# Fused decoder step: queries before keys, 120 decode ticks in pairs within the projection units, and ScalarE's copy ahead of its exponential

## The chip, the cores and the metric

The kernel runs on one core of a Trainium2 chip. The metric is the device time of one execution in microseconds (us). Five engines work beside each other, each on its own instruction stream in program order and held to the others by semaphores: TensorE (PE; its weight loads are PEld), VectorE (DVE), ScalarE (ACT), GpSimd (POOL) and SyncE (SP), which issues most transfers.

## What is computed

One inference step of a two-layer decoder for a prompt of 1024 rows and 8 decode sequences of 8 rows: 1088 rows in all, 1024 features. After a convolution layer the second layer projects shared keys, values, queries and a gate, and both row sets attend to keys, the decode rows to 4096 cached ones as well:

```python
def shared_kv(x, kv_norm, kv_w, k_norm, f_bias):
    proj = rms_norm(x, kv_norm) @ kv_w
    k = rms_norm(proj[..., :E_B] by head, k_norm)      # v and fl follow
    logf = jax.nn.log_sigmoid(fl + f_bias)
def fox_attend(q, k, v, cq, ck, q_pos, k_pos):
    s = q @ k.T * HEAD_DIM ** -0.5 + (cq - ck)         # causal mask
    return softmax(s) @ v
def fox_layer(x, attend, norm_g, w_q, q_norm, w_out):
    qz = rms_norm(x, norm_g) @ w_q
    o = attend(rms_norm(qz[..., :E_B] by head, q_norm))
    return (o * jax.nn.silu(qz[..., E_B:])) @ w_out
```

## The kernel before

**Units.** A unit is one 128x1024 block of weights against all rows: `main` issues 8 steps k of 9 matmuls (lines 693 to 695; each weight and each row is split in a high and a low part). ACT copies the next unit's weights (`hi`, L945), POOL makes their low part (`lo`, L1308). The units of the second layer stand in the order K (8), Q (8), V (8), Z (8, the gate); DVE takes each result out of PSUM (`scaled`, L1760), and `main` of the next Q, K or V unit waits for that, since these use the same three banks. Keys and queries are normed by head: column sums on PE, square root on ACT, a reciprocal and a product on DVE.

**Decode ticks.** The decode attention is 8 sequences b of `T_B` = 36 ticks r, numbered i = 36 b + r, in one order on PE, ACT and DVE. In r 0 to 15 a tick scores the queries against one half group: two 512 KB pages of cached keys (L760; L757 adds the forget bias at even r) into PSUM bank 4, which ACT copies to SBUF after odd r (`scores_out`) and DVE reduces (`group_max`). At r 16 ACT begins the exponentials; from r 17 PE transposes the probabilities (L803), ACT copies them (L1201), and r 18 to 33 multiply two pages of cached values each (L816). Ticks 16, 17, 34 and 35 read no page. SP loads pages into a ring of 4 half groups (`pages`) as PE gives them back, and into one of 8 from half group `H_UNITS` on. `SPOTS` spreads the first `T_UNITS` = 72 ticks over the units one at a time: 4 in each of V2 to V7, 6 in each Z unit.

**Prompt attention.** Four ticks follow the units, then 64 items of one head pair and one query block of 1 to 8 key blocks, in the order 1, 8, 2, 7, 3, 6, 4, 5 (`ticks_of` puts the other 212 ticks between their steps: 4 in 27 items, 3 in 36). In item q PE computes the scores of q, then transposes the probabilities of item q-1 (L883, one head after the other, with ticks around), then multiplies them with the values (L895). ACT, for each head: the ticks' work, the exponential of item q (L1247), the copy of the transposes of q-1 (L1257). The exponential of q writes where the transposes of q-1 read, and the next item's scores overwrite the banks that the exponentials of q read:

```python
                for hl in range(2):
                    for i in ticks_of[q][hl]:
                        decode_tick(i)
                    prompt_exp(2 * q + hl)
                    if q > 0:
                        prompt_evac(2 * q - 2 + hl)
```

The output projection and a last gated embedding follow.

Of the kernel before, what the change touches and what calls it, by code (L numbers as in the profile page):

```python
# [30 lines left out]
P = 128  # L31
# [27 lines left out]
U_CONV, U_OUT, U_PLE, U_F, U_K, U_Q, U_V, U_Z, U_W, U_TAIL = 0, 48, 64, 72, 73, 81, 89, 97, 105, 113  # L59
# [20 lines left out]
def build(nc, xT, pT, wA, wO, wP, wB, wW, cw, est, cst, fcon, bcon, ck, cv, clf, ptab,  # L80
# [10 lines left out]
    with ExitStack() as ctx:  # L91
# [20 lines left out]
        PS = ctx.enter_context(nc.psum_tensor("PS", [P, 8, 512], F32))  # L112
        CHAIN = PS[:, 5:8, :].rearrange("p a n -> p (a n)")[:, 0:R]
# [40 lines left out]
        def ple_tiles(l, x, at_split, at_rest):  # L154
# [28 lines left out]
        RS3 = m("RS3", [P, R])  # L183
        FL = m("FL", [P, R])
# [25 lines left out]

        M4 = Map(at_c + 5 * GP * D)("M4", [P, B_N - B_M4])
# [66 lines left out]
                             "dec_o_t", "dec_o_done"))  # L278
        s_oz, s_y = sem("oz"), sem("x3")
# [63 lines left out]
        def wb(u):  # L343

            if u == U_F:
                return 2 * PAIRS
            if u < U_Q:
                return u - U_K
            if u < U_V:
                return 2 * PAIRS + 1 + u - U_Q  # L350
            return PAIRS + u - U_V if u < U_Z else 3 * PAIRS + 1 + u - U_Z

        def gain_of(u):
            return C_KN if u < U_Q or U_V <= u < U_Z else C_BN
# [5 lines left out]

        def unit_ticks(u):

            if u < U_V + 2:
                return 0, 0
            return (4 * (u - U_V - 2), 4) if u < U_Z else (24 + 6 * (u - U_Z), 6)
# [50 lines left out]
        def _(sp):  # L416
# [70 lines left out]
            def store_normed(p):  # L487

                sp.wait_ge(s_kn, p + 1)
                sp.dma_start(kT[p] if p < PAIRS else qT[p - PAIRS], KN[:]).then_inc(s_kst, 16)  # L490

# [36 lines left out]
            for u in range(U_F, U_V):  # L528
# [4 lines left out]
                if u == U_K + 4:  # L533
                    forget_store()
                if u == U_K + 5:
                    forget_compact()
                if u >= U_K + 5:
                    store_normed(u - U_K - 5)
                if u == U_K + 7:
                    sp.wait_ge(s_xs, 16)  # L540
                    sp.wait_ge(s_gl, KD)
                    pages(0)
                    pages(1)
                if u == U_K + 9:
                    pages(2)
                    pages(3)
                if u == U_K + 10:
                    forget_logs()
                if u == U_K + 11:
                    forget_back()  # L550
            for p in range(U_V - U_K - 5, 2 * PAIRS):
                store_normed(p)
# [54 lines left out]
        def _(pe):  # L607
# [71 lines left out]
            def main(u, st):  # L679
# [3 lines left out]
                for k in range(KD):  # L683
# [14 lines left out]
                    i = tick_after(u, k)  # L698
                    if i is not None:
# [3 lines left out]
            def norm(p):  # L703

                pe.wait_ge(s_sq3, p + 1)
                atleast(pe, s_rs, p)
                colsum(pe, 0, SQ3, w=BONES).then_inc(s_n, 1)

            def transposes(m):

                pe.wait_ge(*((s_rs, 2 * PAIRS) if m == 0 else (s_vr, m)))
# [17 lines left out]
            def decode_side(i, ev):  # L729

                b, r = i // T_B, i % T_B
                if r == 3 and b > 0:
# [3 lines left out]
                if r == 1:  # L736
# [6 lines left out]
            def decode_scores(b, t, x):  # L743

                h = 2 * (16 * b + t) + x
                if x == 0:
# [3 lines left out]
                    else:  # L750
                        pe.wait_ge(s_sc, 9 * b + (1 if t == 1 else t + 1))
                    if h == 0:
                        pe.wait_ge(s_qd, 2 * PAIRS)
# [10 lines left out]
            def new_scores(b, ev):  # L764
# [3 lines left out]
                if b == 0:  # L768
                    pe.wait_ge(s_fwd, 48)
                out = PS[:, 6, 0:RS]  # L770
# [17 lines left out]
            def new_transpose(b, ev):  # L788
# [5 lines left out]
                atleast(pe, s_os, b)  # L794
# [1317 lines left out]
```

## Time and profile before

| | |
|---|---|
| median of 3 runs | 2466.84 us (2466.4 to 2471.3) |
| the profiled execution | 2464.94 us, span 2463.1 us |
| busy in the span | PE 91%, PEld 78%, DVE 53%, ACT 38%, POOL 44% |
| read from and written to memory | 386.81 and 43.87 MB |

The profile is of one execution; the span runs from its first to its last instruction. Busy shares are averages over stages with different limits. A stretch of the span is named by its start and end in us.

### The profile page before, as it was taken

What the parts mean: (1) busy time and instruction counts of PE and PEld (TensorE: products, weight loads), DVE (VectorE), ACT (ScalarE), POOL (GpSimd) and SP (SyncE); (2) the same over time, 40 slices, a digit from 0 to 9 for tenths busy, and PEclk for the clock granted to TensorE, in tenths of its full rate; (3) what the DMA queues carried; (4) which work ended last, traced back from release to release, by engine and by line L of the source; (5) the groups of instructions that cost most, each with busy time, mean ns of one, the idle gap of its engine ahead of it and who ended that gap; (6) DMA issues with size and microseconds to landing.
All of it is one profiled execution on the core that took longest, in us unless ns stands there. A gap on an engine that the chain in (4) does not pass through costs nothing.

```text
span 2463.1 us, 46974 instructions
## 1 busy us (share of the span) xinstructions
PE 2230.6 (91%) x16540; PEld 1914.5 (78%) x16540; DVE 1314.1 (53%) x1892; ACT 941.8 (38%) x1617; POOL 1072.9 (44%) x715
## 2 busy tenths in 40 slices
PE   5999999999348997979999999978988999988999
PEld 3999999999238997979999787745555555558998
DVE  4689889988782006575786211114544544544332
ACT  4566656656451003232322122314445445443121
POOL 0698898889674123443333342221322222211230
PEclk7999999999679998989999999989999999998999
DMA  3222222222133112131422778999999999963112
GB/s 113 66 70 75 75 74 69 75 73 66 46 109 136 46 52 85 64 134 69 143 76 85 259 253 328 337 349 398 398 404 367 415 393 391 344 257 107 55 57 83
DMA packets 137487, 430.96 MB, mean 175 GB/s; under 512 B 23889, under 2 KB 40658, under 8 KB 136162
## 3 DMA queue, kind: packets, MB, share of 16 engines
q1 hardware_dynamic: 121554, 375.94, 41.6%
q0 software_dynamic: 13168, 41.58, 4.8%
q10 hardware_dynamic: 2592, 11.14, 1.1%
q8 instruction: 107, 1.75, 0.3%
q14 instruction: 66, 0.54, 0.1%
HBM read 386.81 MB, written 43.87 MB: 175 GB/s over the span
## 4 chain that ended last, share of the span: by engine, by line
PE 58%; POOL 15%; DVE 9%; issue 8%; ACT 8%; DMA 2%; SPq 1%; ACTq 0%; POOLq 0%; DVEq 0%
POOL ACC L1335 7%; PE PS L597 6%; PE PS L595 6%; PE PS L596 6%; PE PS L693 5%; PE PS L695 5%; PE PS L694 5%; PE PS L816 4%; PE PS L760 3%; PE PS L895 3%; PE PS L869 3%; PE PS L883 2%; POOL ML L1365 2%; PE PS L603 2%; POOL WL L1308 2%
## 5 line engine op out<-in xcount | busy, mean ns | idle before, releaser
L1308 POOL TENSOR_TENSOR WL<-RAW,WH 128x1024 fp32r<-128x1024 f32 (+1 forms) x121 | 306.3, 2532 | 600.7 <-ACT WH L945 596.2
L1648 DVE SCALAR_TENSOR_TENSOR PS<-UX,CWT,PS 128x1024 f32<-128x1024 f32 (+1 forms) x672 | 466.3, 784 | 0.0
L628 PE MATMUL PS<-HH,WH 128*128 128x384 f32 (+1 forms) x1152 | 378.9, 329 | 20.7 <-DVE HL L1634 20.7
L630 PE MATMUL PS<-HH,WL 128*128 128x384 f32 (+1 forms) x1152 | 377.8, 328 | 0.0
L629 PE MATMUL PS<-HL,WH 128*128 128x384 f32 (+1 forms) x1152 | 377.7, 328 | 0.0
L1335 POOL TENSOR_TENSOR ACC<-ACC,PROD 128x1088 f32<-128x1088 f32 x112 | 284.9, 2544 | 31.4 <-ACT PROD L997 25.2
L693 PE MATMUL PS<-GH,WH 128*128 128x384 f32 (+1 forms) x792 | 270.1, 341 | 25.0 <-DVE KC L1760 12.1
L695 PE MATMUL PS<-GH,WL 128*128 128x384 f32 (+1 forms) x792 | 262.0, 331 | 0.0
L694 PE MATMUL PS<-GL,WH 128*128 128x384 f32 (+1 forms) x792 | 261.0, 330 | 0.0
L628 PEld LDWEIGHTS PS<-HH,WH 128*128 128x128 f32 x1152 | 217.6, 189 | 24.7 <-issue 13.7
L945 ACT ACTIVATE WH<-RAW 128x1024 fp32r<-128x1024 f32 (+1 forms) x121 | 131.4, 1087 | 255.1 <-PE PS L597 219.6
L996 ACT ACTIVATE PROD<-UX,CWT 128x1024 f32<-128x1024 f32 x144 | 165.6, 1150 | 147.4 <-POOL ACC L1335 81.7
L629 PEld LDWEIGHTS PS<-HL,WH 128*128 128x128 f32 x1152 | 218.0, 189 | 0.0
L630 PEld LDWEIGHTS PS<-HH,WL 128*128 128x128 f32 x1152 | 217.9, 189 | 0.0
L693 PEld LDWEIGHTS PS<-GH,WH 128*128 128x128 f32 x792 | 150.1, 190 | 50.2 <-issue 24.4
L1247 ACT ACTIVATE PP<-PS,NMX 128x1024 f32<-128x1024 f32 (+7 forms) x128 | 94.7, 740 | 190.2 <-PE PS L883 134.9
L595 PE MATMUL PS<-MH,WH 128*128 128x384 f32 (+1 forms) x384 | 130.3, 339 | 36.9 <-POOL ML L1365 36.3
L694 PEld LDWEIGHTS PS<-GL,WH 128*128 128x128 f32 x792 | 150.0, 189 | 0.1
L1947 DVE TENSOR_REDUCE MXP<-PS 128x1 f32<-128x1024 f32 (+7 forms) x128 | 97.0, 758 | 99.5 <-PE PS L869 99.5
L695 PEld LDWEIGHTS PS<-GH,WL 128*128 128x128 f32 x792 | 149.9, 189 | 0.0
L760 PE MATMUL PS<-KV,QDA 128*32 128x256 f32 x2048 | 139.3, 395 | 4.2 <-DMA KV<-ck 4.2
L595 PE MATMUL PS<-XH,WH 128*128 128x384 f32 (+1 forms) x384 | 127.7, 333 | 13.9 <-DVE XL L1744 13.1
(213 smaller groups left out, 4345.6 us busy)
## 6 DMA issues: line engine op xcount, KB each, us to landing
KV<-ck SPq DMA_DIRECT2D x256, 512.0 KB, 6.8
KV<-cv SPq DMA_DIRECT2D x256, 512.0 KB, 8.4
RAW<-wA SPq DMA_DIRECT2D x48, 512.0 KB, 3.3
RAW<-wP SPq DMA_DIRECT2D x16, 640.0 KB, 3.9
zT_scr<-ZS ACTq DMA_DIRECT2D x16, 544.0 KB, 2.7
Z<-zT_scr SPq DMA_DIRECT2D x16, 544.0 KB, 3.6
RAW<-wB SPq DMA_DIRECT2D x17, 512.0 KB, 3.3
RAW<-wO SPq DMA_DIRECT2D x16, 512.0 KB, 3.3
```

Source lines behind the costliest of these rows:

```text
L595: pe.matmul(out, WH[s][:, kk], xh[:, k, a:b], start=first and k == 0, stop=False)
L628: pe.matmul(out, WH[w][:, kk], HH[:, k, a:b], start=k == 0, stop=False)
L629: pe.matmul(out, WH[w][:, kk], HL[:, k, a:b], start=False, stop=False)
L630: mm = pe.matmul(out, WL[w][:, kk], HH[:, k, a:b], start=False, stop=k == KD - 1)
L693: pe.matmul(out, WH[w][:, kk], GH[:, k, a:b], start=k == 0, stop=False)
L694: pe.matmul(out, WH[w][:, kk], GL[:, k, a:b], start=False, stop=False)
L695: mm = pe.matmul(out, WL[w][:, kk], GH[:, k, a:b], start=False, stop=k == KD - 1)
L760: mm = pe.matmul(PS[32 * j:32 * j + 32, 4, 256 * x:256 * x + 256], QDA[:, b, p, :], KV[ring(h)][:, :, P * p:P * p + P], start=False, stop= ...
L996: act.activation(o[:, 0:SEQ], UX[s][:, j:j + SEQ], ACT.Copy, scale=CWT[s][:, j:j + 1])
L1308: pool.tensor_tensor(WL[s][:, 0:n], RAW[s][:, 0:n], WH[s][:, 0:n].bitcast(F32), ALU.subtract).then_inc(s_lo, 1)
L1335: pool.tensor_tensor(ACC[:], ACC[:], PROD[(s * NT + q) % 2][:], ALU.add).then_inc(s_add, 1)
L1648: i = dve.scalar_tensor_tensor(out=o, in0=x, scalar=w[:, j:j + 1], in1=o, op0=ALU.mult, op1=ALU.add)
```

## The change

- The queries' units come before the keys'. Decode ticks begin in the third K unit: 15 in K2 to K7, 1 in V1, 6 in V2 and V3, 7 in V4 to V7, 8 in each Z unit, `T_UNITS` = 120 in all and `H_UNITS` = 108 half groups where 64 were. An even and an odd tick stand together (`ticks_after`), after evenly spaced steps k. The prompt's items are left 168 ticks: 3 in 42 items, 2 in 21.
- To make room, the norm's square root, reciprocal and product work in PSUM (`NCHAIN`), and `FL` moves into the end of the scores' buffer `SC`. Keys and queries are stored from ACT's queue; K weights come through POOL's queue as V and Z did.
- Sequence 0 is ready before the new values are: its sum over the new rows is made later, at tick 68 (`first_new`), with buffers of its own; its new scores come at r 15.
- In the prompt's items ACT copies the older item's transposes ahead of the exponential.

The core of the diff, with constants and tables first and then SP, PE, ACT, POOL and DVE:

```diff
-U_CONV, U_OUT, U_PLE, U_F, U_K, U_Q, U_V, U_Z, U_W, U_TAIL = 0, 48, 64, 72, 73, 81, 89, 97, 105, 113
+U_CONV, U_OUT, U_PLE, U_F, U_Q, U_K, U_V, U_Z, U_W, U_TAIL = 0, 48, 64, 72, 73, 81, 89, 97, 105, 113
...
+        NCHAIN = PS[:, 0:3, :].rearrange("p a n -> p (a n)")[:, 0:R]
...
-        RS3 = m("RS3", [P, R])
-        FL = m("FL", [P, R])
+        FL = Map(m.at + 4 * (PAST + P - R))("FL", [P, R])
...
+        UNIT_TICKS = (0, 0, 2, 2, 2, 3, 3, 3) + (0, 1, 6, 6, 7, 7, 7, 7) + (8,) * PAIRS
...
-        SPOTS = {0: (), 4: (1, 3, 5, 7), 6: (1, 2, 3, 5, 6, 7)}
-        def tick_after(u, k):
-            first, n = unit_ticks(u)
-            return first + SPOTS[n].index(k) if k in SPOTS[n] else None
-        T_UNITS, T_LEAD, T_END = 24 + 6 * PAIRS, 4, T_B * DB + 4
-        H_UNITS = 32 * T_UNITS // T_B
+            return sum(UNIT_TICKS[:u - U_K]), UNIT_TICKS[u - U_K]
+        def ticks_after(u, k):
+            i, n = unit_ticks(u)
+            groups, end = [], i + n
+            while i < end:
+                e = min(end, i + (1 if i % 2 or i % T_B == 16 else 2))
+                groups.append(range(i, e))
+                i = e
+            places = [(j + 1) * KD // len(groups) - 1 for j in range(len(groups))]
+            return groups[places.index(k)] if k in places else ()
+        NEW_AT = (15,) + (1,) * (DB - 1)
+        I_FIRST = T_B + 32
+        T_UNITS, T_LEAD, T_END = sum(UNIT_TICKS), 4, T_B * DB + 4
+        H_UNITS = sum(i % T_B < 16 or 18 <= i % T_B < 34 for i in range(T_UNITS)) // 4 * 4
         N_ITEMS, N_STEPS = NQ * PAIRS, 16 * DB
...
+            sp.wait_ge(s_xs, 16)
+            sp.wait_ge(s_gl, KD)
+            pages(0)
+            pages(1)
+            forget_logs()
+            forget_back()
+            pages(2)
+            pages(3)
...
-                    i = tick_after(u, k)
-                    if i is not None:
+                    for i in ticks_after(u, k):
                         decode_tick(i)
                         decode_side(i, 0)
...
             def norm(p):
                 pe.wait_ge(s_sq3, p + 1)
-                atleast(pe, s_rs, p)
-                colsum(pe, 0, SQ3, w=BONES).then_inc(s_n, 1)
+                atleast(pe, s_kn, p)
+                for a, b in ((0, 512), (512, 1024), (1024, R)):
+                    mm = pe.matmul(NCHAIN[:, a:b], BONES, SQ3[:, a:b], start=True, stop=True)
+                mm.then_inc(s_n, 1)
...
+                if i == I_FIRST:
+                    first_new()
+                if i == I_FIRST + 2:
+                    pe.wait_ge(s_oe, 2)
+                    pe.transpose(PS[:, 6, 0:P], OE0[:], IDENT).then_inc(s_to, 1)
+                if r == NEW_AT[b]:
                     new_scores(b, ev)
...
+            def first_new():
+                pe.wait_ge(s_vr, PAIRS)
+                pe.wait_ge(s_dv, 18)
+                for y in range(4):
+                    mm = pe.matmul(PS[32 * y:32 * y + 32, 6, 0:4 * HD], PTN0[:, 32 * y:32 * y + 32],
+                                   VNW[:, 4 * HD * y:4 * HD * y + 4 * HD], start=True, stop=True)
+                mm.then_inc(s_fn, 1)
...
-                for r, (a, b) in enumerate(RCH):
-                    g = act.activation(RS3[:, a:b], bank(0, r)[:, 0:b - a], ACT.Sqrt, scale=scale,
-                                       bias=CST[:, eps:eps + 1])
+                scale, eps = (1.0, C_EPQ) if p < PAIRS else (1.0 / HD, C_EPS)
+                g = act.activation(NCHAIN, NCHAIN, ACT.Sqrt, scale=scale, bias=CST[:, eps:eps + 1])
...
             def sample_columns(p):
                 act.wait_ge(s_kn, p + 1)
-                if p == PAIRS:
+                act.dma_start(qT[p] if p < PAIRS else kT[p - PAIRS], KN[:]).then_inc(s_kst, 16)
...
-                weights_hi(U_K + p + 1)
+                weights_hi(U_Q + p + 1)
+                ticks(U_Q + p)
...
                         decode_tick(i)
-                    prompt_exp(2 * q + hl)
                     if q > 0:
                         prompt_evac(2 * q - 2 + hl)
+                    prompt_exp(2 * q + hl)
...
-                if U_V <= u + 3 < U_W:
+                if U_K <= u + 3 < U_W:
...
-                dve.reciprocal(RS3[:], RS3[:]).then_inc(s_rc, 1)
+                dve.reciprocal(NCHAIN, NCHAIN).then_inc(s_rc, 1)
...
-                dve.scalar_tensor_tensor(out=KN[:], in0=KC[p % 2][:], scalar=CST[:, gain:gain + 1], in1=RS3[:],
+                dve.scalar_tensor_tensor(out=KN[:], in0=KC[p % 2][:], scalar=CST[:, gain:gain + 1], in1=NCHAIN,
                                          op0=ALU.mult, op1=ALU.mult).then_inc(s_kn, 1)
...
+            def first_new():
+                dve.wait_ge(s_fn, 1)
+                dve.wait_ge(s_oe, 1)
+                dve.scalar_tensor_tensor(out=OD[:], in0=PS[:, 6, 0:4 * HD], scalar=RID0[:], in1=M4[:],
+                                         op0=ALU.mult, op1=ALU.mult).then_inc(s_fo, 1)
+                dve.wait_ge(s_fo, 1)
+                dve.tensor_reduce(OT0[:], OD[:].rearrange("p (g d) -> p d g", d=HD), AX_X, ALU.add).then_inc(s_fo, 1)
+                dve.wait_ge(s_fo, 2)
+                dve.tensor_tensor(OE0[:, 0:HD], OE0[:, 0:HD], OT0[:], ALU.add).then_inc(s_fo, 1)
+                dve.wait_ge(s_fo, 3)
+                dve.tensor_copy(OE0[:, HD:2 * HD], OE0[:, 0:HD]).then_inc(s_oe, 1)
...
+                ticks(U_Q + p)
                 atleast(dve, s_kn, p - 1)
-                scaled(KC[p % 2], U_K + p, 1, s_kc)
+                scaled(KC[p % 2], U_Q + p, 1, s_kc)
```

On PE at the end of the third K unit (the same place in the order of units held the third Q unit), PS is PSUM, GH, GL and WH, WL the parts of rows and weights, SQ3 the squares for the norm's column sums. Before:

```order
L694 MATMUL PS<-GL_108,WH1_68 128x320
L695 MATMUL PS<-GH_107,WL1_70 128x320
L603 MATMUL PS<-SQ3_112,FCON_50 128x384 x2
L603 MATMUL PS<-SQ3_112,FCON_50 128x320
L693 MATMUL PS<-GH_107,WH0_67 128x384
```

And now:

```order
L694 MATMUL PS<-GL_108,WH1_68 128x320
L695 MATMUL PS<-GH_107,WL1_70 128x320
L763 MATMUL PS<-CB_120,BCON_126 128x512
L766 MATMUL PS<-KV0_128,QDA_127 32x256 x8
L766 MATMUL PS<-KV1_129,QDA_127 32x256 x8
L707 MATMUL PS<-SQ3_112,FCON_50 128x512 x2
L707 MATMUL PS<-SQ3_112,FCON_50 128x64
L693 MATMUL PS<-GH_107,WH0_67 128x384
```

Two ticks (KV are page buffers, QDA the queries, CB the bias) now stand between the unit's last matmul and the norm's column sums. On PE after step k = 3 of the third Z unit, before:

```order
L695 MATMUL PS<-GH_107,WL1_70 128x320
L757 MATMUL PS<-CB_121,BCON_127 128x512
L760 MATMUL PS<-KV2_131,QDA_128 32x256 x8
L693 MATMUL PS<-GH_107,WH1_68 128x384
L694 MATMUL PS<-GL_108,WH1_68 128x384
```

And now:

```order
L695 MATMUL PS<-GH_107,WL1_70 128x320
L763 MATMUL PS<-CB_120,BCON_126 128x512
L766 MATMUL PS<-KV2_130,QDA_127 32x256 x8
L766 MATMUL PS<-KV3_131,QDA_127 32x256 x8
L795 MATMUL PS<-FCON_50,OE_182 128x128
L693 MATMUL PS<-GH_107,WH1_68 128x384
```

Both halves of a group stand together where one stood (the OE row belongs to the sequence before). On ACT in a prompt item of 6 key blocks (768 columns; the older item has 3, 384 columns), PP is the exponential's output, PT the copy of transposes, PTD and SC a tick's work. Before:

```order
L1247 ACTIVATE PP0_166,SMP0_140<-PS,NMX0_136 128x768
L1257 ACTIVATE PT0_168<-PS 128x384
L1201 ACTIVATE PTD1_125<-PS 128x512
L1208 ACTIVATE SC_118,SMD_145<-SC_118,NGM_147 128x512
L1247 ACTIVATE PP1_167,SMP1_141<-PS,NMX1_137 128x768
L1257 ACTIVATE PT1_169<-PS 128x384
```

And now:

```order
L1279 ACTIVATE PT0_171<-PS 128x384
L1269 ACTIVATE PP0_169,SMP0_139<-PS,NMX0_135 128x768
L1279 ACTIVATE PT1_172<-PS 128x384
L1269 ACTIVATE PP1_170,SMP1_140<-PS,NMX1_136 128x768
L1219 ACTIVATE PTD1_124<-PS 128x512
```

The copy stands first for each head, and this item has less of the ticks' work.

## Rows read from the trace of the kernel before

**Rows 1.** Stretches: busy PE, PEld, DVE, ACT, POOL, then granted clock, DMA share, GB/s.
```profile
1099.00:1325.00 226.00, 220.60 (x1239) 208.54 (x1240) 154.84 (x108) 58.20 (x95) 79.24 (x47) 0.99 0.29 97
1325.00:1469.00 144.00, 136.47 (x1038) 115.61 (x1037) 42.84 (x59) 24.26 (x44) 52.20 (x43) 1.00 0.65 216
1469.00:1629.00 160.00, 157.63 (x1374) 122.05 (x1376) 23.12 (x52) 45.30 (x70) 41.35 (x36) 1.00 0.93 335
1629.00:1656.00 27.00, 14.28 (x154) 5.45 (x147) 4.85 (x16) 5.34 (x11) 12.90 (x22) 0.68 0.86 324
1656.00:2200.00 544.00, 493.72 (x5761) 292.62 (x5759) 252.12 (x638) 255.02 (x632) 131.66 (x246) 0.97 0.99 386
```

**Rows 2.** PE's groups in 1656 to 2200: busy, mean ns | idle before, releasers.
```profile
L883 PE MATMUL PS<-FCON,PP 128*128 128x128 f32 x540 | 85.5, 285 | 14.1 <-ACT PT L1257 13.8
L895 PE MATMUL PS<-PT,VP 128*64 128x128 f32 x1052 | 74.1, 287 | 19.8 <-ACT PT L1257 19.0
```

**Rows 3.** Timelines of PE and ACT in a prompt item: start, length, [idle before].
```profile
1919.52 0.52 PE L883 MATMUL PS<-FCON,PP 128*128 128x128 f32 x3
1921.56 1.19 PE L895 MATMUL PS<-PT,VP 128*64 128x128 f32 x12 [1.52 <-ACT PT L1257]
...
1920.14 0.90 ACT L1247 ACTIVATE PP<-PS,NMX 128x768 f32<-128x768 f32 x1 [0.76 <-PE PS L883]
1921.03 0.48 ACT L1257 ACTIVATE PT<-PS 128x384 f32<-128x384 f32 x1
```

**Rows 4.** Stretches with the DMA engines full, as in rows 1.
```profile
1700.00:1800.00 100.00, 92.61 (x1117) 54.75 (x1117) 47.89 (x124) 47.56 (x119) 20.90 (x39) 1.00 1.03 404
1580.00:1590.00 10.00, 10.00 (x92) 7.69 (x91) 1.42 (x3) 1.30 (x3) 0.82 (x2) 1.00 1.01 308
```

**Rows 5.** The page's DMA issues: count, KB of one, us to landing.
```profile
KV<-ck SPq DMA_DIRECT2D x256, 512.0 KB, 6.8
```

**Rows 6.** Timeline of PE around ticks: single, pair, and single with transposes.
```profile
1356.67 0.39 PE L757 MATMUL PS<-CB,BCON 96*128 96x512 bf16 x1
1356.99 1.07 PE L760 MATMUL PS<-KV,QDA 128*32 128x256 f32 x16
1357.99 0.45 PE L693 MATMUL PS<-GH,WH 128*128 128x384 f32 x1
1358.27 0.34 PE L694 MATMUL PS<-GL,WH 128*128 128x384 f32 x1
1358.45 0.35 PE L695 MATMUL PS<-GH,WL 128*128 128x384 f32 x1
...
1628.26 1.93 PE L760 MATMUL PS<-KV,QDA 128*32 128x256 f32 x32
...
1596.66 0.66 PE L803 MATMUL PS<-FCON,SC 128*128 128x128 f32 x4
1597.08 0.43 PE L693 MATMUL PS<-GH,WH 128*128 128x384 f32 x1
```

**Rows 7.** Timelines of PE and DVE at the end of unit V2.
```profile
1374.18 0.45 PE L693 MATMUL PS<-GH,WH 128*128 128x384 f32 x1 [1.63 <-DVE KC L1760]
...
1372.11 0.69 DVE L1862 TENSOR_REDUCE MXD<-SC 128x1 f32<-128x512 f32 x1 [8.26 <-ACT SC L1194]
1372.71 1.41 DVE L1760 TENSOR_TENSOR KC<-PS,RSTD 128x384 f32<-128x384 f32 x3
```

**Rows 8.** DVE's reciprocals, as in rows 2: in SBUF, and into PSUM.
```profile
L1767 DVE RECIPROCAL RS<-RS 128x1088 f32<-128x1088 f32 x16 | 111.2, 6953 | 26.0 <-ACT RS L1135 25.9
L1665 DVE RECIPROCAL PS<-MU 128x1088 f32<-128x1088 f32 x1 | 7.0, 6961 | 15.8 <-ACT MU L1050 15.8
```

**Rows 9.** Timeline of PE in the first prompt item.
```profile
1641.62 0.59 PE L757 MATMUL PS<-CB,BCON 96*128 96x512 bf16 x1 [3.15 <-DMA KV<-ck]
...
1650.20 0.58 PE L757 MATMUL PS<-CB,BCON 96*128 96x512 bf16 x1 [3.25 <-DMA KV<-ck]
```

More of the change, by code:

```diff
@@ L526, in forget_back @@
                 sp.dma_start(FL[0:H, :], lfT).then_inc(s_fin, 16)
-            for u in range(U_F, U_V):
+            for u in range(U_F, U_K):
                 raw(u, wB[wb(u)], u % 2)
@@ L532, in _ @@
                     sp.dma_start(xS, X2[:]).then_inc(s_xs, 16)
-                if u == U_K + 4:
+                if u == U_Q + 4:
                     forget_store()
-                if u == U_K + 5:
+                if u == U_Q + 5:
                     forget_compact()
[L537 to L552, printed above, removed]
+            sp.wait_ge(s_xs, 16)
[6 more added lines that the diff above has]
+            pages(3)
             def raw_out(m):
@@ L1085, in unit @@
                     if not (end and l == 1):
-                        hi_next(u0, s, i, KD * P if end else SLOT, gained=end, less=PAIRS * l)
+                        hi_next(u0, s, i, KD * P if end else SLOT, gained=end, less=3 * PAIRS // 2 * l)
                     act.wait_ge(s_gate, KD * l + m + 1)
@@ L1213, in forget_exp, with ticks @@
                 act.activation(FC_E[:], FC_E[:], ACT.Exp).then_inc(s_fe, 1)
+            def ticks(u):
+                for k in range(KD):
+                    for i in ticks_after(u, k):
+                        decode_tick(i)
             for p in range(2 * PAIRS):
-                weights_hi(U_K + p + 1)
+                weights_hi(U_Q + p + 1)
+                ticks(U_Q + p)
                 if p >= 2:
@@ L1233, in _ @@
                     norm(2 * PAIRS - 1)
-                for k in range(KD):
-                    i = tick_after(u, k)
-                    if i is not None:
-                        decode_tick(i)
+                ticks(u)
             silu(PAIRS - 1)
@@ L1838, in decode_tick @@
                 b, r = i // T_B, i % T_B
-                if r == 3 and b > 0:
+                if r == 3 and b > 1:
                     decode_heads(b - 1)
+                if i == I_FIRST + 3:
+                    decode_heads(0)
                 if b == DB:
                     return
+                if i == I_FIRST:
+                    first_new()
                 if r < 16 and r % 2:
                     group_max(b, r // 2)
-                if r == 1:
+                if r == NEW_AT[b]:
                     new_max(b)
@@ L1897, in decode_heads, with ticks @@
                 o.then_inc(s_os, 1)
+            def ticks(u):
+                for k in range(KD):
+                    for i in ticks_after(u, k):
+                        decode_tick(i)
             scaled(FL, U_F, 1, s_fx, H)
@@ L1921, in _ @@
                 u = U_V + m
-                for k in range(KD):
-                    i = tick_after(u, k)
-                    if i is not None:
-                        decode_tick(i)
+                ticks(u)
                 if m < PAIRS:
```

108 lines of the change are left out of this document (61 added, 47 removed).

## The prediction, made before the changed kernel was run

> **What bounds the kernel now.** I read the page first (shares and transfers over the span), then the busy time by stage, then PE's groups with the waits before them, then the timelines. PE is busy 91% of the span, so a stage is worth what PE loses in it. By stage [rows 1]: the K and Q units (1099 to 1325) and the Z units (1469 to 1629) leave PE idle for 5.4 us of 226 and 2.4 of 160, the V units for 7.5 of 144. The prompt attention is different: from 1656 to 2200 PE is idle 544 - 493.7 = 50.3 us, and the 27 us ahead of it hold another 12.7 idle and run at a mean granted clock of 0.68, so partly at 1.2 GHz. The transfers show the reverse picture [rows 1]: 97 GB/s in K and Q, 216 in V, 335 in Z, 386 with a DMA share of 0.99 in the attention. One hundred us of it run at 404 GB/s with a share of 1.03 [rows 4], and I take that as the ceiling.
>
> So the attention sits under two limits at once, the transfers and PE's waits. Which of them ends last? Of the 50.3 us that PE idles, 13.8 + 19.0 = 32.8 are put down to ACT's copies of the transposes (PT) [rows 2], so PE's waits do. The timeline of one item shows how [rows 3]: PE's transposes end at 1920.04, ACT takes the exponential of the newer item first (1920.14 to 1921.03) and the copy only then, and PE stands 1.52 us before its product with the values. 0.89 of the 1.52 us is that exponential.
>
> **What the change costs and brings, part by part.**
>
> *A tick's price.* A scoring tick at even r takes 1.32 us of PE (1356.67 to 1357.99: bias, then 8 matmuls recorded as 16 passes), at odd r 1.00; and the first unit matmul behind it comes 0.28 after its forerunner where 0.18 is usual [rows 6]. I charge 0.2 for going in and out, 0.1 of it seen in that row and as much again chosen for the way in. Two single ticks cost 0.32 + 2.0 + 0.4 = 2.7 us, a pair 0.32 + 1.9 + 0.2 = 2.4 (two ticks in 1.93 us [rows 6]). Ticks on values cost the same without the bias and with 0.42 for four transposes [rows 6]: 2.8 as two singles, 2.5 as a pair.
>
> *K units.* 15 ticks, 7.5 pairs: +18 us. Where a pair stands behind the last step of a unit (K2, K3, K4, K6), DVE must take the group's maximum before it takes the unit's result out of PSUM, and the next unit waits for that. V2 shows this chain today: ACT's copy, 0.69 for the maximum, 1.41 for the result, and PE idle 1.63 us behind its transposes [rows 7]. Four times 1.7: +7. Sum +25.
>
> *V and Z units.* They hold 64 half groups of pages now (32 of each kind, as singles: 16 x 2.7 + 16 x 2.8 = 88 us), 93 then (45 scoring, 48 on values, nearly all paired: 22.5 x 2.4 + 24 x 2.5 = 114, and 1 for the few singles). +27. The wait of rows 7 stands at four unit ends today and at two then (V1, V5): -3. `first_new` is 8 passes on PE and some 2 us on DVE beside it: +1. Sum +25.
>
> *The attention* loses the same 44 half groups, 28 scoring and 16 on values: 14 x 2.4 + 8 x 2.5 and one round of new scores, -55. Moved work alone thus brings only what pairing saves, less the new waits: -5.
>
> *Transfers.* A half group is two pages of 512 KB [rows 5], 1.05 MB. The Z units move 335 GB/s x 160 us = 53.6 MB [rows 1]; they take 58 half groups then where they took 42, so 70.4 MB. PE needs 160 + (14 x 2.4 + 15 x 2.5 - 8 x 2.7 - 13 x 2.8) + 1 = 174 us for them. That asks for 405 GB/s, the ceiling itself, with a ring of four half groups; and a full stretch of today's Z units ran at 308 [rows 4]. From below: at 404 all of it is hidden, 0. From above: at the 335 of today 70.4 MB take 210 us, +36. I take 375, between the full stretches' 404 and 335: 188 us, **+14**. What is late then is PE's next pair, in waits well under a microsecond. The V units ask for (216 x 144 + 14 MB) / 156 us, 290 GB/s: free. In the attention 144 half groups remain of 188; 544 x 386 GB/s less 46 MB over some 480 us is 340 GB/s, so the ceiling no longer touches it.
>
> A rule speaks against this part. The Trainium skill, "DMA: Bandwidth & Descriptors", section "Where 436 GB/s comes from", says that transfers from memory into SBUF are bound by the memory side at about 358 GB/s a core, below the fabric's 435. By it the Z units would need an estimated 197 us, and the sum below would be 9 us higher. The trace does not agree: 404 GB/s stood for 100 us here [rows 4], on one core running alone. So the rule gets no chance beyond the first rival's, whose case it would make at 2452.
>
> *ACT's order.* The exponential of q cannot start before the transposes of q-1 end, since it writes where they read; in both orders ACT therefore starts at the same event, and only the order of two jobs turns. PE gets its copy earlier by the exponential, 0.89 of 1.52 us in rows 3, 59%. Of the 32.8 us [rows 2] that is 19; the three items behind 2200, which have no ticks to cover anything, have five such waits: 4 or 5 more by the same row. From above: all of 32.8 and 7. From below: the exponential now ends later by the copy (0.48 in rows 3), the next item's scores overwrite what it reads, and 44 fewer half groups stand in between to cover it, so a wait before the scores can take the place of the old one: 0, or a loss of 5. I take **-24**.
>
> *The start of the attention.* Item 0 has four ticks today, each of which needs pages that have hardly been asked for: waits of 3.15 and 3.25 us among others [rows 9]. Then it has three, r = 16, 17 and 18, of which one reads pages: -5 (0 to -8). Fewer long idles also mean less time at 1.2 GHz; 0.97 over 544 us [rows 1] is 16 us lost, of which I give back a quarter: -4 (0 to -10).
>
> *At nothing*: the reciprocal, 6.95 us in SBUF and 6.96 into PSUM [rows 8], so moving the norm to PSUM does not lengthen DVE's chain; the 16 stores issued by ACT and 8 weight loads by POOL, which are busy 58 and 79 of 226 us in K and Q [rows 1]. If that cover were gone, their issues would cost about 10 us.
>
> **Sum.** +25 +25 -55 +14 -24 -5 -4 = -24 us. The profiled execution took 2464.9 us (span 2463.1 and 1.8 around it), so 2441; the median of the runs stands 1.9 above it: **2443 us**. About 0.2%, 5 us, is what a measurement of this kernel can tell from no change.
>
> **Rivals.**
>
> *The Z units become bound by transfers* (the other side: slower). For: the needed 405 GB/s, a ring of four, today's share of 0.93, a full stretch at 308 [rows 1, 4]. Against: 404 elsewhere. At 335 the term is +36 and the sum -2: 2465, no change. At 308, 229 us, +55: +17, 2484. It decides from about 330 GB/s down, where it eats the whole gain. Chance 0.13.
>
> *Cover lost.* In the attention the chain scores, maximum, exponential, next scores replaces the wait for the copy, because items with 2 or 3 ticks have less to hide it than items with 3 or 4. For: PE's idle has other causes for 17.5 of the 50.3 us [rows 1, 2], and the two exponentials of an item take as long as rows 3 show whoever stands first. Against: the exponentials have a whole product with values to run under. ACT's term halves or goes to nothing: 2455 to 2467. Chance 0.20. That ACT's new order does nothing falls in here.
>
> *More than that.* The Z units keep up (-14), and the removed idle takes the waits in full (-33 - 7 where -24 is counted): 2443 - 14 - 16 = 2413. For: PE idles 2.4 us in the Z units today at a share of 0.93 [rows 1], so a ring of four kept up nearly at the ceiling. Chance 0.15.
>
> **Chances and range.** Forecast 0.52, the rivals 0.13, 0.20 and 0.15. Faster by over 0.2% (below 2462): nearly all of the first and last, half of cover lost: 0.76. Within 0.2%: the rest of cover lost, some of the first rival: 0.12. Slower: 0.12. The forecast's own range is 2430 to 2456. The range that should hold 8 in 10 leaves out the worst of the transfer rival and the best of the last: **2416 to 2467**.
>
> **What the profile will show.** Right: the attention begins some 60 to 65 us later and lasts some 85 to 90 less; GB/s in the Z units near 375 and below 360 after; idle before the product with values (L895's heir) put down to PT under 10 us; new short waits of PE for KV in the Z units, summing to 10 or 15. The K units with pairs show gaps near 5.5 us between unit matmuls. Wrong: waits for KV above 30 us, or a clock below 0.95 in the Z units; idle before the scores' first matmuls (L860's heir) put down to PP, which stands for cover lost; ACT late for a tick's copy because the square root or a store stands ahead of it.

## The result, and the profile after

The changed kernel took 2446.1 us (median of 4 runs, 2444.9 to 2446.6) against 2467.6 for the kernel before: 0.991 of its time, 95% interval 0.9892 to 0.9927. Faster, by 21.5 us where 24 were forecast. The profiled execution took 2446.6, its span 2444.7, so 18.4 less than the span before. That is the difference that the stages below add up to.

The stretches again (columns as in [rows 1], bounds moved with the stages: K and Q, V, Z units, lead ticks with items 0 and 1, attention).

```profile
1099.00:1345.50 246.50, 241.11 (x1490) 215.72 (x1490) 158.61 (x114) 58.63 (x76) 83.54 (x55) 0.99 0.44 149
1345.50:1504.00 158.50, 151.14 (x1292) 126.37 (x1291) 44.88 (x65) 32.88 (x62) 52.13 (x42) 0.99 0.77 285
1504.00:1692.50 188.50, 171.90 (x1605) 133.46 (x1604) 28.25 (x64) 50.51 (x82) 42.55 (x39) 0.96 0.96 360
1692.50:1733.00 40.50, 27.76 (x223) 13.63 (x223) 9.99 (x24) 11.41 (x27) 16.55 (x29) 0.71 0.91 321
1733.00:2190.00 457.00, 424.52 (x4952) 258.31 (x4950) 231.43 (x604) 229.00 (x571) 126.88 (x237) 0.99 0.93 356
```

PE's groups in the last of them; L902 and L914 answer to [rows 2].

```profile
L902 PE MATMUL PS<-FCON,PP 128*128 128x128 f32 x538 | 83.8, 284 | 1.3 <-ACT PT L1279 1.3
L826 PE MATMUL PS<-KV,PTD 128*32 128x256 f32 x1216 | 82.2, 388 | 13.6 <-DMA KV<-cv 8.3 <-ACT PTD L1219 5.0
L914 PE MATMUL PS<-PT,VP 128*64 128x128 f32 x1052 | 71.3, 280 | 5.2 <-ACT PT L1279 5.0
...
L879 PE MATMUL PS<-CP,BCON 96*128 96x512 bf16 (+3 forms) x176 | 42.3, 328 | 4.8 <-ACT PP L1269 4.6
```

The waits for ScalarE's copy have gone from 32.8 to 6.3 us, and two others are new: 4.6 for PP ("cover lost", in small part) and 8.3 for pages, which in the timeline is a single wait. By stage, profiled execution against profiled execution, from each stage's first PE instruction (the Z units to their last matmul):

| stage | before | after | measured | forecast |
|---|---|---|---|---|
| start of the Q or K units | 1099.8 | 1099.0 | -0.8 | 0 |
| K and Q units | 226.1 | 246.5 | +20.4 | +25 |
| V units | 143.7 | 158.6 | +14.9 | with Z |
| Z units | 158.5 | 190.7 | +32.2 | +39 (25 + 14), with V |
| lead ticks, items 0 and 1 | 37.2 | 38.5 | +1.3 | -5 |
| items 2 to 63 | 570.0 | 483.6 | -86.4 | -83 (55 + 24 + 4) |
| behind them | 227.7 | 227.7 | 0 | 0 |

The total is close and each stage within about 8 us. That alone does not say the reasons are right: 55 and 24 stand in one line, and no trace of the two kernels parts them.

Three waits that the forecast did not name are seen in the timelines. First, in Z4 (timelines of PE, ACT and DVE):

```profile
1610.54 0.47 PE L805 MATMUL PS<-FCON,SC 128*128 128x128 f32 x1 [5.31 <-ACT SC L1226]
...
1606.68 1.11 ACT L1178 ACTIVATE KC<-KC 128x1088 f32<-128x1088 f32 x1 [2.48 <-DVE KC L1787]
1607.70 1.04 ACT L964 ACTIVATE WH<-RAW 128x1024 fp32r<-128x1024 f32 x1
1608.76 1.28 ACT L1226 ACT_TABLE_LOAD   x1
1610.05 0.35 ACT L1226 ACTIVATE SC<-SC,NGM 128x64 f32<-128x64 f32 x1
...
1605.15 0.15 DVE L1901 TENSOR_SCALAR NGM<-GMD 128x1 f32<-128x1 f32 x1
```

The tick r = 16 of batch 2 is the first of Z4, one step behind the last scores at Z3's end. Its exponential was ready to start at 1605.3, and stood behind a silu, a weight copy and a table load. Second, in the lead ticks and in item 1 (PE):

```profile
1703.69 0.59 PE L763 MATMUL PS<-CB,BCON 96*128 96x512 bf16 x1 [3.22 <-DMA KV<-ck]
...
1727.12 1.94 PE L826 MATMUL PS<-KV,PTD 128*32 128x256 f32 x16 [5.01 <-DMA KV<-cv]
```

The matmul of 0.59 us takes 0.39 elsewhere: from there through item 0 (1703 to 1716) the granted clock is 0.50, which is 1.2 GHz. Third, in item 55: PE's wait, what SP waited for between 2080 and 2160 (here, then between 2080 and 2200 in the kernel before), SP's issues, and two stretches.

```profile
2146.45 1.94 PE L826 MATMUL PS<-KV,PTD 128*32 128x256 f32 x16 [8.28 <-DMA KV<-cv]
...
SPq L558 <- PE PS L888: 26.7, 1, 26.7
...
SPq L558 <- PE PS L869: 10.2, 1, 10.2
...
2110.01 1.43 SPq L518 DMA_DIRECT2D KV<-cv  x2
2138.20 1.03 SPq L558 DMA_DIRECT2D RAW<-wW  x2
2140.00 10.29 SPq L518 DMA_DIRECT2D KV<-cv  x10
...
2125.00:2140.00 15.00, 11.60 (x132) 7.30 (x132) 9.19 (x24) 8.66 (x23) 2.51 (x6) 1.00 0.09 22
2140.00:2155.00 15.00, 8.31 (x86) 4.98 (x86) 1.92 (x7) 5.23 (x12) 0.00 (x0) 0.77 1.05 397
```

The loads of the first two W units stand in SP's queue behind a fixed half group, 16 from the end, and wait for the scores of item 55, the last of the seventh head pair. Pages behind them wait too. With fewer ticks per item that half group now comes earlier against the items, the wait is 26.7 us instead of 10.2, the ring of eight half groups runs dry and the DMA engines stand at 22 GB/s.

### The profile page after: what moved, and what is told of

The parts are those of the page before. It is cut to its first block, busy times and chain, and to the rows that moved or that the text cites. A ratio compares the mean times of both kernels' runs of the same rounds, so it can differ in the third digit from the quotient of the medians.

```text
span 2444.7 us, 46947 instructions
## 1 busy us (share of the span) xinstructions
PE 2212.0 (90%) x16540; PEld 1906.6 (78%) x16540; DVE 1312.3 (54%) x1895; ACT 936.8 (38%) x1585; POOL 1076.3 (44%) x723
## 4 chain that ended last, share of the span: by engine, by line
PE 56%; POOL 15%; DVE 8%; issue 7%; ACT 6%; DMA 6%; SPq 1%; ACTq 0%; POOLq 0%; DVEq 0%
POOL ACC L1357 7%; PE PS L597 6%; PE PS L595 6%; PE PS L596 6%; PE PS L693 5%; PE PS L695 5%; PE PS L694 5%; PE PS L766 4%; PE PS L826 4%; PE PS L914 3%; PE PS L888 2%; PE PS L902 2%; POOL ML L1387 2%; POOL WL L1330 2%; DMA KV<-cv 2%
## 5 line engine op out<-in xcount | busy, mean ns | idle before, releaser
L826 PE MATMUL PS<-KV,PTD 128*32 128x256 f32 x2048 | 137.1, 394 | 26.2 <-DMA KV<-cv 20.2
L1279 ACT ACTIVATE PT<-PS 128x512 f32<-128x512 f32 (+2 forms) x192 | 87.0, 489 | 154.8 <-PE PS L902 153.9
## 6 DMA issues: line engine op xcount, KB each, us to landing
zT_scr<-ZS ACTq DMA_DIRECT2D x16, 544.0 KB, 2.7
Z<-zT_scr SPq DMA_DIRECT2D x16, 544.0 KB, 3.6
```

Of the source, the lines that this page charges most:

```text
L826: mm = pe.matmul(PS[32 * y:32 * y + 32, 4, 0:4 * HD], PTD[j % 2][:, kk, 32 * y:32 * y + 32], KV[ring(h)][:, kk - 2 * x, 4 * HD * y:4 * HD ...
```

## The experiments

Every run was timed in several rounds against the kernel before; the ratios are to it.

**swap_only**

```diff
--- before
+                    if q > 0:
+                        prompt_evac(2 * q - 2 + hl)
                     prompt_exp(2 * q + hl)
-                    if q > 0:
-                        prompt_evac(2 * q - 2 + hl)
```

> The kernel before with one part of the change alone: in each prompt item ScalarE copies the older item's transposes first and takes the newer item's exponential after. Units, ticks and loads stay as they were. Theory of the prediction: this order alone is worth 24 us (19 in the items with ticks, 5 in the last three), so about 2443 against 2467, and PE's idle before its product with the values and before the transposes, put down to PT, falls from 32.8 us to under 15. Rival, cover lost: the scores of the next item wait for the later exponential instead (idle before them put down to PP, over 10 us in all), and the time is 2455 to 2467. Rival, the order does more than the prediction's term since the items here hold 3 or 4 ticks to cover the exponential: 2430 or less.

2439.7 us, 0.9889 (0.9872 to 0.9906). ScalarE's order alone brings 27, as much as the whole change or more (the two intervals overlap). Its stretches and groups (1700 to 2150; 1656 to 2180):

```profile
1700.00:2150.00 450.00, 418.69 (x5028) 249.93 (x5025) 220.61 (x559) 216.93 (x541) 112.90 (x211) 0.99 1.02 402
...
L816 PE MATMUL PS<-KV,PTD 128*32 128x256 f32 x1520 | 100.4, 387 | 15.2 <-ACT PTD L1201 7.6 <-DMA KV<-cv 7.0
L883 PE MATMUL PS<-FCON,PP 128*128 128x128 f32 x540 | 84.2, 284 | 0.8 <-ACT PT L1257 0.8
L895 PE MATMUL PS<-PT,VP 128*64 128x128 f32 x1052 | 71.6, 281 | 3.5 <-ACT PT L1257 3.2
L757 PE MATMUL PS<-CB,BCON 96*128 96x512 bf16 x44 | 17.3, 394 | 9.9 <-DMA KV<-ck 5.7 <-ACT SC L1194 3.7
```

The waits for PT fall from 32.8 to 4.0, but pages now hold PE 12.7 us and more where before had 2.3, and the attention from 1700 to 2150 runs at the ceiling of [rows 4]. Taking one limit away ran into the other.

**no_swap**

```diff
--- after
+                    prompt_exp(2 * q + hl)
                     if q > 0:
                         prompt_evac(2 * q - 2 + hl)
-                    prompt_exp(2 * q + hl)
```

> The changed kernel with ScalarE's old order: exponential of the newer item first, copy of the older one's transposes second. Theory of the prediction: moving ticks brings next to nothing by itself (its terms sum to 0 with the clock and the start), so without the order the time is 2446 + 24 = 2470, the time of before. Rival: the moved ticks carry the gain, because fewer ticks per item leave ScalarE more time; then it stays within 2446 to 2455. The waits put down to PT come back to 25 us or more by the theory, stay under 15 by the rival.

2504.1 us, 1.0146 (1.0124 to 1.0168): 58 more than the changed kernel and 37 more than before. Both theories missed the time: without the order the moved ticks lose. PE's groups from 1733 to 2235:

```profile
L902 PE MATMUL PS<-FCON,PP 128*128 128x128 f32 x524 | 84.1, 288 | 24.4 <-ACT PT L1279 24.0
...
L914 PE MATMUL PS<-PT,VP 128*64 128x128 f32 x1052 | 74.7, 289 | 25.1 <-ACT PT L1279 24.1
```

48.1 us stand where before had 32.8. Item 29 shows why, here in no_swap (PE, then ACT):

```profile
1965.74 0.55 PE L902 MATMUL PS<-FCON,PP 128*128 128x128 f32 x3
1966.22 1.07 PE L826 MATMUL PS<-KV,PTD 128*32 128x256 f32 x16
1968.62 0.52 PE L902 MATMUL PS<-FCON,PP 128*128 128x128 f32 x3 [1.33 <-ACT PT L1279]
...
1967.11 0.90 ACT L1269 ACTIVATE PP<-PS,NMX 128x768 f32<-128x768 f32 x1 [3.94 <-DVE NMX L2006]
1967.90 0.19 ACT L1269 ACTIVATION_READ_ACCUMULATOR PP<-PS,NMX 128x1 f32 x1
1968.00 0.48 ACT L1279 ACTIVATE PT<-PS 128x384 f32<-128x384 f32 x1
```

and the same item of the changed kernel:

```profile
1942.00 0.55 PE L902 MATMUL PS<-FCON,PP 128*128 128x128 f32 x3
1942.48 1.07 PE L826 MATMUL PS<-KV,PTD 128*32 128x256 f32 x16
1943.48 0.55 PE L902 MATMUL PS<-FCON,PP 128*128 128x128 f32 x3
...
1942.64 0.49 ACT L1279 ACTIVATE PT<-PS 128x384 f32<-128x384 f32 x1 [3.05 <-PE PS L902]
1943.36 0.90 ACT L1269 ACTIVATE PP<-PS,NMX 128x768 f32<-128x768 f32 x1 [0.23 <-DVE NMX L2006]
```

The exponential starts here when VectorE has the maximum (NMX), not when the transposes end. In the old order the copy stands behind it, so PE waits for scores, maximum, exponential and copy in a row. Copying first takes PE out of that chain: the copy starts 0.64 us after the transposes began (1942.00 to 1942.64), where it took 2.26 (1965.74 to 1968.00). Fewer ticks between scores and transposes make the old chain bare more often (an item of two ticks has none there): what ScalarE's exponentials waited for, in the attention before and in no_swap (us in all, times, longest):

```profile
ACT PP L1247 <- DVE NMX L1951: 38.7, 9, 7.5
...
ACT PP L1269 <- DVE NMX L2006: 76.9, 19, 6.2
```

These are idle times of ScalarE, not what PE lost. Counted from the end of the transposes to the maximum, the delay is 6.6 us in all before (11 heads) and 12.9 in no_swap (20). The late maximum is thus one part of the story; the other is the cover itself, as PE's mean waits for PT in an item show (us, from the four traces):

| ticks in the item | before (old order) | no_swap (old order) | swap_only (new order) | changed kernel (new order) |
|---|---|---|---|---|
| 4 | 0.3 | | 0.0 | |
| 3 | 0.9 | 0.8 | 0.2 | 0.1 |
| 2 | | 1.2 | | 0.2 |

With the old order each tick that leaves an item bares more of the wait for the exponential and the copy; with the new order there is little left to bare.

**late_w**

```diff
--- after
-                if h == 2 * N_STEPS - 16:
+                if h == 2 * N_STEPS - 8:
```

> The changed kernel with the loads of the first two W units' weights asked for 8 half groups of pages later in SP's queue (behind 8 from the end where 16 stood). Theory: in the changed kernel SP stands 26.7 us at that load for the scores of pair 7, all pages behind it wait too, the ring of eight runs dry and PE stands 8.28 us in item 55, which then runs at a mean granted clock of 0.81. Without it 9 to 11 us go: about 2436. Rival: the transfers are behind anyway, so PE's wait only moves to later pages, 2443 to 2446. Second rival: the weights now come too late for the W units and what is won is lost there, 2446 or more.

2432.4 us, 0.9867 (0.9847 to 0.9888), 14 less than the changed kernel, more than the theory's 9 to 11. Items 2 to 63 take 474.8 us, 8.8 less than there; 5 of the rest lie in the Z units, where the two programs are the same and two executions differ, so the load itself is worth about 9. SP's wait is nearly gone:

```profile
SPq L558 <- PE PS L888: 2.2, 1, 2.2
```

**z4_split**

```diff
--- after: UNIT_TICKS
-(8,) * PAIRS
+(8, 8, 8, 9, 7, 8, 8, 8)
```

> The changed kernel with nine ticks in Z3 and seven in Z4 where eight and eight stood, so that the tick r = 16, whose transposes need the batch's exponential, no longer stands one step behind the last scores at a unit's end but two steps behind them in the middle of a unit. Theory: PE's 5.31 us of idle in Z4 (the exponential stood behind a silu, a weight copy and a table load) falls to 1 or less, and the 5 us at a granted clock of 0.66 behind it go too: 5 us, about 2441. Rival, the Z units are bound by transfers: the transfers run on during that idle (382 and 329 GB/s there), so what is taken away comes back as waits for pages and the time stays 2445 to 2447.

2450.9 us, 0.9927 (0.991 to 0.9944): no gain. PE's groups over the Z units, in z4_split and (last two rows) in the changed kernel:

```profile
L826 PE MATMUL PS<-KV,PTD 128*32 128x256 f32 x480 | 30.9, 391 | 7.1 <-DMA KV<-cv 7.1
L766 PE MATMUL PS<-KV,QDA 128*32 128x256 f32 x448 | 28.3, 383 | 7.1 <-DMA KV<-ck 7.1
```

```profile
L826 PE MATMUL PS<-KV,PTD 128*32 128x256 f32 x480 | 29.8, 386 | 3.8 <-DMA KV<-cv 3.8
L766 PE MATMUL PS<-KV,QDA 128*32 128x256 f32 x448 | 28.7, 392 | 4.8 <-DMA KV<-ck 4.8
```

The 5.3 us wait is gone, 5.6 more are waited for pages in these two groups, and the Z units take 190.7 us in both. So that stall cost nothing by itself: the transfers ran on during it. The rival, the Z units bound by transfers, holds here.

The next five start from late_w. The first four of them ran on another chip, where the kernel before took 2464.2 us (2466.9 beside late_w), so by the ratios they stand 1 to 3 us further behind late_w than their times say.

**lw_half**

```diff
--- late_w, in pages
+                    if 46 <= h < H_UNITS and kk:
+                        sp.dma_start(KV[s][0:64, kk, :], src[0:64]).then_inc(s_kv[s], 16)
```

> late_w with less to transfer in the Z units: of the second page of each half group from number 46 to 107 only 64 of the 128 rows are loaded, the rest keeps what an older page left there, so part of the decode is computed on other data; instructions of PE and their order stay. 62 times 0.26 MB, 16 MB of some 70, are gone from the Z units. Theory: the Z units are bound by transfers (361 GB/s, DMA share 0.96, 14 us of waits for KV, and in z4_split a removed wait came back as others of that kind), so these waits go with what they cost in the clock: 12 to 18 us, 2414 to 2420 against late_w's 2432. Rival: the waits come from the ring of four and the time one page takes to land (6.2 us), whatever the rate, and remain: 2428 to 2434.

2459.0 us, 0.9979 (0.9963 to 0.9995): 27 slower than late_w, with less to transfer. Neither expectation came; since the DMA engines stayed as busy as they were (lw_cols, below), the run does not answer its question.

**lw_z7**

```diff
--- late_w: UNIT_TICKS
-(8,) * PAIRS
+(7,) * PAIRS
```

> late_w with seven ticks in each Z unit where eight stood; eight ticks move back into the attention. If the Z units are bound by transfers, 8.4 MB less at 361 GB/s make them 23 us shorter, and the attention has 8 ticks of 1.2 us more: 13 us less in all, 2419. If PE bounds them, both sides are the ticks' 9.6 us and the time stays 2432. Between: the 14 us of waits for KV go, and nothing else: 2420 to 2426. Against all of them: the attention runs at 356 GB/s now, and with more pages it reaches the ceiling again; then the pages cost there what they save here.

2437.7 us, 0.9896 (0.9873 to 0.9919), 5 above late_w. The Z units take 164.4 us, 21.4 less than late_w's 185.8, as the transfers' 23 had it; the attention from item 0 on takes 521.9 instead of 498.6, 23.3 more. Eight ticks cost 2.9 us each there, not 1.2. Item 0 waits for pages (4.24 and 4.42 us), but items 0 and 1 together are only 2.4 longer; items 2 to 63 are 20.9 longer. These in lw_z7, then in late_w:

```profile
1711.00:2206.00 495.00, 455.54 (x5235) 277.96 (x5235) 250.34 (x644) 245.15 (x614) 129.90 (x241) 0.98 0.91 343
...
1728.60:2203.00 474.40, 443.06 (x5129) 271.44 (x5129) 251.44 (x639) 241.99 (x601) 130.26 (x240) 0.99 0.90 345
```

PE is busy 12 us longer and idle 8 longer, 6 of these before the transposes that wait for the decode exponential (10.3 us instead of 4.4), and no page is waited for there. The time came out as the last clause of the expectation has it, its reason did not: the transfers stay below the ceiling.

**lw_k0**

```diff
--- late_w: UNIT_TICKS
-(0, 0, 2, 2, 2, 3, 3, 3)
+(0,) * PAIRS
```

> late_w without ticks in the K units; the 15 ticks that stood there go to the end, so that the attention has 15 ticks (13 or 16 half groups) more, and the units V and Z do other ticks than before in the same number. The prediction's terms: K 20.5 us shorter as measured, the attention longer by 7.5 pairs of 2.4 = 18 and a part of the old transfer limit: about the same, 2430 to 2434. Rival: the attention is bound by transfers as soon as it holds 16 half groups more (16.8 MB at 404 GB/s are 42 us), then 2450. Other rival: more ticks in the attention cover ScalarE's work, and it gains: 2425 or less.

2432.9 us, 0.988 (0.9859 to 0.9902): as late_w. K and Q are 20.0 shorter (226.7), V 4.0, the Z units 2.8 (183.0), the attention 22.4 longer (521.0), in the profiled executions. The ticks in the K units bring nothing that can be measured.

**lw_singles**

```diff
--- late_w, in ticks_after
-                e = min(end, i + (1 if i % 2 or i % T_B == 16 else 2))
+                e = i + 1
```

> late_w with every tick of the units in a place of its own, none in pairs; number of ticks in each unit as there. 53 pairs become 106 singles: 6 in the K units, 16 in V, 31 in Z. The prediction's price (2.7 or 2.8 for two singles, 2.4 or 2.5 for a pair) makes PE's work 0.3 x 53 = 16 us longer. Theory: in K and V all of it shows, 22 x 0.3 = 7, in Z little, since PE waits there for pages anyway: +7 to +12, 2439 to 2444. Rival: all of it shows, 2448. Other rival: singles ask for pages more evenly, so that the waits for KV fall by as much: 2430 to 2434.

2438.4 us, 0.9897 (0.9877 to 0.9917), 6 above late_w at the edge of what the intervals part. K and Q are 2.1 longer (6 pairs at 0.3 make 1.8), V 2.3, the Z units 2.0 with 31 pairs undone. So the price of a pair fits in K, and in Z the waits for pages hide most of it (they fall from 7.2 us to 0.6); but 3 us of the profiled difference lie ahead of the Q units, where the programs are the same.

**lw_cols**

```diff
--- late_w, in pages
+                    if 46 <= h < H_UNITS and kk:
+                        sp.dma_start(KV[s][:, kk, 0:512], src[:, 0:512]).then_inc(s_kv[s], 16)
```

> lw_half once more with the saving taken from the columns: of the second page of each half group from number 46 to 107 all 128 rows are loaded, 512 of the 1024 columns each; the rest keeps what an older page left there, so part of the decode is computed on other data. In lw_half the DMA engines stayed as busy (0.97) with 16 MB less, so it took no work from them and told nothing of the question. Theory: the waits for pages in the Z units (10 us there, 7 in the first items) are the DMA engines' time; rows half as long take it from them, the DMA share in the Z units falls below 0.9, the waits there go, and the time is 2415 to 2422 against late_w's 2432. Rival: they come from the ring of four and the time one page takes to land: then they stay at 10 us though the share falls, 2428 to 2434.

2425.1 us, 0.9832 (0.9813 to 0.9852), between the two. Stretches of the Z units in late_w, lw_half and lw_cols:

```profile
1504.00:1692.00 188.00, 173.92 (x1647) 135.52 (x1648) 28.28 (x64) 51.08 (x82) 42.55 (x39) 0.97 0.97 367
...
1504.00:1692.00 188.00, 162.19 (x1499) 124.37 (x1490) 26.37 (x62) 48.19 (x78) 41.52 (x37) 0.95 0.97 254
...
1504.00:1692.00 188.00, 178.63 (x1736) 138.41 (x1734) 31.73 (x71) 52.90 (x86) 42.62 (x39) 0.98 0.88 299
```

With the share at 0.88 the Z units take 176.9 us instead of 185.8 (late_w) or 190.7 (the changed kernel): transfers cost them 9 to 14. Of the waits for pages there 0.8 us stay where late_w has 7.2, as the theory has it. From the lead ticks to item 1 they stay as they were (9.6 and 9.3 us): those pages are loaded whole again, and SP stands 6.8 us there for the last Z unit's store to land. That fits a time between the two expectations.

**swap_late**, the diff of swap_only and that of late_w on the kernel before.

> swap_only with the W units' first loads 8 half groups later in SP's queue, as in late_w: the fourth corner beside before, no_swap and late_w. Theory: the attention of swap_only runs at the ceiling of the transfers (402 GB/s over 450 us, share 1.02), its SP wait of 8.9 us leaves eight half groups in the ring, so the later load brings 0 to 4 us: 2436 to 2440. Then the moved ticks are worth 4 to 8 us beside the new order (late_w 2432). Rival: it gains as late_w did, 10 or more, and stands below 2430; then the moved ticks bring nothing or lose.

2437.9 us, 0.9889 (0.9871 to 0.9907): 2 below swap_only, within the intervals. The late weights cost only where the ring runs dry.

**no_swap_late**, the diff of no_swap on late_w.

> no_swap with the same later load of the W units' weights. Theory: the 8.5 us of waiting in item 55 and the low clock behind it go, 10 to 14 us: 2490 to 2494, so that the moved ticks without ScalarE's new order lose 23 to 27 us against before, since items with fewer ticks wait longer for the copy (62 us put down to PT where before has 44). Rival: what no_swap lost was mostly the late pages, and it falls to 2475 or less.

2494.0 us, 1.0115 (1.0096 to 1.0135), the upper end of the theory. With these the square is whole, and no corner has PE waiting for SP's late loads (the kernel before keeps them in their old place, where its ring does not run dry): old order 2466.4 and 2494.0 (ticks of before, ticks moved), new order 2437.9 and 2432.4. The order is worth 28 with the old ticks and 62 with the new ones; the ticks cost 28 under the old order and bring 5 under the new; the intervals of swap_late and late_w overlap, so these 5 are not shown. Items 2 to 63 take 570.0, 534.2, 544.0 and 474.8 us, in the same order.

**lw_start**

```diff
--- late_w
-            due = T_UNITS + T_LEAD + -(-(q + 1) * (T_END - T_UNITS - T_LEAD) // (N_ITEMS - 1))
+            due = T_UNITS + T_LEAD + -(-max(q - 1, 0) * (T_END - T_UNITS - T_LEAD) // (N_ITEMS - 3))
```

> late_w with the attention's first two items without ticks; its 168 ticks are spread over the 61 items behind them. Theory: in late_w the two items stand 5 to 6 us for pages that SP could only ask for when the last Z unit's store had landed (it waits 6.7 us for it), much of it at half the clock; they then take 6 to 7 us each and the pages arrive meanwhile, and the later items have transfers to spare (361 GB/s): 6 to 9 us less, 2423 to 2426. Rival: the DMA engines idle once the ring of eight is full, the pages lost there come back as waits later, and the two items without ticks wait for ScalarE: 2430 to 2434.

2433.8 us, 0.9867 (0.9847 to 0.9887): as late_w. Items 0 and 1 take 11.6 us instead of 23.8, items 2 to 63 487.2 instead of 474.8. The rival's time came, its reason in part: no wait for a page is left in the attention (6.9 in late_w), so the pages did not come back as waits; PT's waits are 17.4 us instead of 13.4, PTD's 8.9 instead of 6.4, and the ticks' own work moved into the later items.

## Why the prediction was right, and where not

**The bound.** Right: two limits at once, transfers and PE's waits for ScalarE. swap_only hits the first (402 GB/s), no_swap the second (48.1 us of PT waits). What followed from it was not drawn: where two limits hold together, lifting one brings out the other, and the terms for them cannot be priced apart and added.

**The attention's -55 and ACT's -24.** This is the step that failed, though their sum held (-86.4 measured, with the clock's -4, against -83): two errors of opposite sign met, and that was luck. Under the old order and with SP's load moved, the moved ticks shorten items 2 to 63 by 35.8 (570.0 to 534.2), not 55. The -55 counted the ticks' own work and nothing for the waits that they covered: PE's waits for PT in these items rise from 43.7 to 64.1 us, which is the size of what is missing. The new order then takes 59.4 (534.2 to 474.8), not 24: these waits fall to 13.4. (Together that is 95.2; the changed kernel's 86.4 is 8.8 less by SP's load.) The -24 let 59% of each wait go, from one item; swap_only alone takes 33.4 of 43.7.

One sentence at fault is "in both orders ACT therefore starts at the same event". It was read off one item where the transposes end last [rows 3]; elsewhere the maximum does (11 heads before, 20 with fewer ticks), and there the old order made the copy, and PE, wait for the maximum too. The bound from below had the sign of the cover reversed: fewer ticks make the old order dearer, and with it the gain of the new one larger. Of the rivals, cover lost came in small part (4.6 us for PP), and the half of the last one that takes the waits in full came nearly whole.

The low clock went with the waits: from no_swap_late to late_w the mean granted clock over the attention rises from 0.943 to 0.976, and (0.057 x 558.9) - (0.024 x 498.6) is 20 of the 60 us between them. This is an estimate from above, since it counts idle time too; over PE's busy time alone it is 17, and no run holds one of the two while the other changes.

**Why swap alone came out as forecast.** 27 for 24, by another sum, so by luck: PT's waits fell by 28.8 in the stretch of [rows 2] where 19 were counted, new waits for pages took about 12 back, and the clock was better.

**K units, +20.4 for +25.** Mis-sized: the stall behind a pair. A unit with one pair and the stall of 0.68 us takes 17.1 where 13.9 is usual, 3.2 and not 2.4 + 1.7. The column sums of `norm`, which stand behind the pair, cover the rest of VectorE's chain, and the gap between unit matmuls is 4.9 us where 5.5 was said (PE at the end of K4, the view cut at 1290):

```profile
1289.64 1.62 PE L707 MATMUL PS<-SQ,FCON 128*128 128x512 f32 x5
1291.95 0.44 PE L693 MATMUL PS<-GH,WH 128*128 128x384 f32 x1 [0.68 <-DVE KC L1787]
```

**V and Z units, +47 for +39.** In late_w, no_swap, no_swap_late and lw_start, where these units are the same, they are +42 to +46, so the miss is 3 to 8 us. The forecast named neither the 5.3 in Z4 nor 2.8 of waits for pages in V4, but the first cannot stand in the sum: z4_split took it away and the Z units stayed as long. What makes the miss was not parted. Transfers: 360 GB/s where 375 was taken, 9 to 14 us by lw_cols where +14 stood, and waits for pages of 14 us from Z0 to item 0 where 10 or 15 were said. The first rival's case (335 GB/s or less) did not come; z4_split, lw_z7 and lw_cols show that the stage does sit at that limit.

**Start of the attention, +1.3 for -5.** Item 0 reads fewer pages and waits for none, but the Z units leave the ring empty, and SP stands 6.5 us there for the last Z unit's store to land (7.7 in the kernel before, a wait that the forecast did not name): the lead ticks wait 4.3 us for their pages, and item 1 5.4. The wait moved.

**Not seen at all:** SP's 26.7 us at the W units' weights, worth about 9 to 10 us (8.8 in items 2 to 63 by late_w, 10 between no_swap and no_swap_late). The row for it was there in the trace of before, a wait of 10.2 us at the same instruction, behind which PE waited for no page.

**At nothing:** the start of the attention apart, no stage shows a cost of the stores on ACT's queue or the norm in PSUM; neither was tried alone.

**The rule of the Trainium skill**, "DMA: Bandwidth & Descriptors", section "Where 436 GB/s comes from", of about 358 GB/s a core stood against 404 in the trace of before. The runs go on disagreeing: swap_only held 402 for 450 us. The 360 of the Z units is close to the rule's figure, but in late_w some slices of the same stage, 4.8 us each, run at 407 to 419, so it does not speak for the rule.

## What to carry to other kernels

Where two limits hold a stage together, make the four corners of the square before giving either change a price: here one part alone brought 27 to 28, the other alone lost 28, and behind the first it brought 5 that the intervals do not part from nothing. What the change gained can be had by ScalarE's order alone, a move of two lines. When work between a producer and its consumer is taken out, look for queues whose order was hidden by it: an engine that must wait for a late input (the exponential for its maximum) holds everything behind it, and so does a load in SP's queue with a condition of its own. The fastest version here that computes everything is the changed kernel with that load moved by eight half groups, 0.9867 of the time before; lw_k0 and lw_start stand level with it.

## What the runs showed of the hardware that was not expected

Loading 64 of 128 rows did not relieve the DMA engines: in lw_half the Z units moved 254 GB/s at a share of 0.97, where whole pages moved 367 at 0.97. Half the columns did save: 299 GB/s at 0.88. Why rows and columns differ so was not tried.
